# Re-timed weight splits, norms' powers and output gathering in a two-block hybrid kernel; scores of four 32-row heads gathered by one set of copies

## The diff under test

- Scores: the four 32-row heads of a unit are gathered by one set of seven copies of twice the width, the gathered scores have four buffers instead of two, and the split of the second key chunk goes from between the gathers to the levels stage behind them.
- Mixer's output: gates are applied by halves of columns, between half splits; the transposes of the gated mix are issued inside the last part of the wv product, which now ends bank by bank.
- Cross-attention: heads 2 and 3 leave their outputs in PSUM banks 4 and 5, and the first half of the wo product starts after the outputs of heads 0 and 1.
- Norms: the first layer's norm takes one power of four numbers instead of two powers one behind the other; in the layers and FFNs one half of a split goes ahead of the mean and the other behind the power; in an FFN the row is spread ahead of the third chunk. The last norm's squares are summed by 16 matmuls into PSUM instead of by VectorE.

```diff
-        pM = (area(7808, 2, P), area(8064, 2, P))
+        pM = [area(7808 + 256 * i, 2, P) for i in (0, 1, 2, 3, 0, 1, 2, 3)]
+        pM_quads = area(7808, 4, P)
...
+        CROSS_BANKS = (0, 1, 4, 5)
...
             def stat_col(k):
+                if k == N_LAST:
+                    for i in range(KT):
+                        if i % 2 == 0:
+                            pe.wait_ge(n_sq, stat_no(k) + i // 2)
+                        for t in range(TT):
+                            ins = pe.matmul(ps[:, stat_bank(k), t:t + 1], squares_of(k)[:, i, t * P:(t + 1) * P], ones[:],
+                                            start=i == 0 and t == 0, stop=i == KT - 1 and t == TT - 1)
+                    ins.then_inc(n_col, 1)
+                    return
...
             def square_rows(c0):
...
+                for k in range(6):
+                    chunk(c0 + k // 2, k % 2)
+                    for bank in range(4):
+                        ins = rows(k, bank)
+                    ins.then_inc(used, 1)
+                pe.wait_ge(sq_out, 4)
+                turn_mixed(0)
+                chunk(c0 + 3, 0)
+                chunk(c0 + 3, 1)
+                for bank in range(4):
+                    if bank == 3:
+                        turn_mixed(1)
+                    rows(6, bank)
+                    ins = rows(7, bank)
+                    if bank < 3:
+                        ins.then_inc(m["pe_vb"], 1)
+                ins.then_inc(used, 2)
...
                 up(1, 1, 5, lambda: stat_col(k_left))
-                up(2, 0, 6, lambda: stat_row(k_left))
+                stat_row(k_left)
+                up(2, 0, 6)
...
             attention(0, CROSS)
-            pe.wait_ge(at_ol, 4)
-            outputs(C_O, lambda k: None)
+            outputs(C_O, lambda k: pe.wait_ge(at_ol, 4 if k >= 4 else 2))
...
             def norm(k):
-                pool.wait_ge(n_ms, stat_no(k))
-                power(stat[:, RS + 2 * k:RS + 2 * k + 2] if k != N_MID else stat[:, RS + 18:RS + 20], ms_of(k), 2, n_rs)
-                if k == N_MID:
-                    pool.wait_ge(n_ms, stat_no(k, 1))
-                    power(stat[:, RS + 2 * k:RS + 2 * k + 2], ms_of(k), 2, n_rs)
+                pool.wait_ge(n_ms, norm_no(k))
+                at, n = (18, 4) if k == N_MID else (2 * k, 2)
+                power(stat[:, RS + at:RS + at + n], stat[:, MS + at:MS + at + n], n, n_rs)
...
                 sums(k)
+                dve.wait_ge(hi_done[0], c0 + 3 - 2 * n)
+                dve.tensor_tensor(w_lo[:, 0, 0:1024], raw[:, 0, 0:1024], w_hi[:, 0, 0:1024].bitcast(F32), ALU.subtract)
                 mean(k)
-                split_part(c0 + 2, 0, 3072, 0)
+                dve.wait_ge(n_rs, norm_no(k))
+                dve.tensor_tensor(w_lo[:, 0, 1024:2048], raw[:, 0, 1024:2048], w_hi[:, 0, 1024:2048].bitcast(F32), ALU.subtract).then_inc(lo_done[0], 1)
                 copy_row(k)
...
-            def picked(n):
-                dve.wait_ge(m["pe_sc"], n + 1)
-                if n >= 2:
-                    dve.wait_ge(m["pe_o"], n)
+            def picked(n, heads):
+                dve.wait_ge(m["pe_sc"], n + heads // 2)
+                if n >= 4:
+                    dve.wait_ge(m["pe_o"], n + heads // 2 - 3)
+                bank = score_banks(n)[0]
+                out, scores = pM[n] if heads == 2 else pM_quads, ps[:, bank:bank + heads]
...
-            for n, (u, h0) in enumerate(UNIT_PAIRS):
-                picked(n)
-                if u + 2 < len(UNITS) and (n + 1 == len(UNIT_PAIRS) or UNIT_PAIRS[n + 1][0] > u):
+            for u, (t, g) in enumerate(UNITS):
+                picked(PAIRS_TO[u - 1] if u else 0, 2 if g else 4)
+                if u + 2 < len(UNITS):
                     faded(u + 2)
-                if n == 2:
-                    split_now(C_K + 1)
...
             chunk_states(0)
+            split_part(C_K + 1, 1, chunk_size(C_K + 1), 0)
             for lev in range(5):
+                if lev == 1:
+                    split_part(C_K + 1, 1, chunk_size(C_K + 1), 1)
...
-                split_now(b + 2)
+                split_part(b + 2, b % 2, chunk_size(b + 2), 0)
                 mean(N_MID + 2 * l)
+                dve.wait_ge(n_rs, norm_no(N_MID + 2 * l))
+                split_part(b + 2, b % 2, chunk_size(b + 2), 1)
```

More of the change, by code:

```diff
@@ L326, in hybrid_two_block_kernel @@
             sem(n) for n in ("n_sq", "n_sum", "n_col", "n_ms", "n_rs", "n_row", "n_copied"))
-        h_hi, h_lo, bank_done, mid_rs = sem("h_hi"), sem("h_lo"), sem("bank_done"), sem("mid_rs")
+        h_hi, h_lo, bank_done = sem("h_hi"), sem("h_lo"), sem("bank_done")
         t_ps, t_hi, t_lo = sem("t_ps"), sem("t_hi"), sem("t_lo")
@@ L343, in hybrid_two_block_kernel @@
             "pool_rsB", "dve_qkB", "pe_zc", "act_zcd", "pe_gl", "dve_ll", "act_ll", "pe_dq", "act_dq", "dve_kd", "act_kd", "dve_g",
-            "act_gB", "pool_rope", "pe_qkA", "act_qkA", "pool_ktA", "pool_x0", "pe_rB", "act_rB", "pool_rB", "pe_kdT", "dve_kdT",
+            "act_gB", "pool_rope", "pe_qkA", "act_qkA", "pe_vb", "pool_ktA", "pool_x0", "pe_rB", "act_rB", "pool_rB", "pe_kdT", "dve_kdT",
             "pool_natB", "pe_tB", "dve_tB", "pool_kt", "pe_scA", "dve_pA", "pe_kkB", "dve_nB",
@@ L522, in rs_of @@
         def rs_of(k, t):
-            return stat[:, RS + 2 * k + t:RS + 2 * k + t + 1]
+            at = RS + (20 if k == N_MID else 2 * k) + t
+            return stat[:, at:at + 1]
         def mid_of(t):
@@ L533, in stat_bank, with norm_no @@
             return {N_X: 6, N_MEM: 7, N_Q: 6, N_FFN: 3, N_MID: 6, 5: 3, 6: 6, 7: 3, N_LAST: 4}[k]
+        def norm_no(k):
+            return k + 1
         def stat_no(k, second=0):
@@ L566, in unit @@
                         v=[[v_mem[:, b, (2 * h + d) * P:(2 * h + d + 1) * P] for b in range(2)] for d in range(2)],
-                        o=[ps[:, h, d * T + t * P:d * T + t * P + P] for d in range(2)],
+                        o=[ps[:, CROSS_BANKS[h], d * T + t * P:d * T + t * P + P] for d in range(2)],
                         mask=None, scale=-(256 ** -0.5))
@@ L672, in w, with turn_mixed @@
                         w_lo[:, slot, 0:n].rearrange("p (k c) -> p k c", c=cols))
-            def turn_mixed():
-                for i, q in enumerate(QUARTERS):
-                    pe.wait_ge(m["dve_on"], q // 2 + 1)
+            def turn_mixed(half):
+                pe.wait_ge(m["dve_on"], half + 1)
+                for i in (2 * half, 2 * half + 1):
+                    q = QUARTERS[i]
                     for j in range(4):
@@ L703, in stat_row @@
             def stat_row(k):
-                pe.wait_ge(n_rs, stat_no(k))
+                pe.wait_ge(n_rs, norm_no(k))
                 for t in range(TT):
@@ L755, in square_rows, with rows, output @@
             def square_rows(c0):
[L757 to L769, removed]
+                def rows(k, bank):
+                    t, half = bank // 2, bank % 2
+                    hi, lo = w(k // 2 % 2, 2048, D)
+                    return mm3(ps[:, bank, :], hT_hi[:, k, t * P:(t + 1) * P],
+                               hT_lo[:, k, t * P:(t + 1) * P], hi[:, k % 2, half * 512:half * 512 + 512],
+                               lo[:, k % 2, half * 512:half * 512 + 512], k == 0, k == KT - 1)
+                for k in range(6):
[15 more added lines that the diff above has]
+                ins.then_inc(used, 2)
+            def output(c0, k, parts=(0, 1), o_hi=None, o_lo=None, bank_free=None):
                 i, kk = k // 2, k % 2
@@ L776, in output @@
                 for j in range(4 * parts[0], 4 * parts[-1] + 4):
+                    if bank_free and j % 2 == 0:
+                        bank_free(j // 2)
                     ins = mm3(ps[:, j // 2, j % 2 * T:j % 2 * T + T], hi[:, kk, j * P:(j + 1) * P], lo[:, kk, j * P:(j + 1) * P],
@@ L782, in output, with outputs @@
                     ins.then_inc(used, 1)
-            def outputs(c0, ready):
+            def outputs(c0, ready, bank_free=None):
                 for k in range(KT):
                     ready(k)
-                    output(c0, k)
+                    output(c0, k, bank_free=bank_free if k == 0 else None)
             def column_chunk(c0, i, k_left, bank0=0):
@@ L1087, in unit_values @@
                     v = ZV + 256 + 64 * o
-                    ins = pe.matmul(ps[:, 7, 64 * o:64 * o + 64], pM[n % 2][:, h], z[:, t, v:v + 64], start=True, stop=True)
+                    ins = pe.matmul(ps[:, 7, 64 * o:64 * o + 64], pM[n][:, h], z[:, t, v:v + 64], start=True, stop=True)
                 ins.then_inc(m["pe_o"], 1)
@@ L1156, in chunk_inter @@
                 ins.then_inc(m["pe_inter"], 1)
-            chunk_states(0)
             for t in range(TT):
@@ L1163, in _ @@
                 ins.then_inc(m["pe_xB"], 1)
+                if t == 0:
+                    chunk_states(0)
             def lower(lev, b):
@@ L1267, in _ @@
             square_rows(C_V)
[L1268 to L1272, removed]
```

(95 more changed lines are left out.)

## The program it belongs to

```python
def reference(x, mem, ...):             # SEQ = MEM_LEN = 256, D_MODEL = 1024
    # first block: mixer of four groups, cross-attention, conv FFN
    h = x
    h = h + _hybrid_mixer(_rmsnorm(h, mix_norm_w), ...)  # retention, gated delta, 2 x gated linear
    h = h + _memory_cross_attn(_rmsnorm(h, xattn_norm_w), mem_n, wq, wk, wv, wo)  # 4 heads of 256
    h = h + _conv_ffn(_rmsnorm(h, ffn_norm_w), w_up, conv_w, w_down)              # D_FF = 2816
    x = _rmsnorm(h, final_norm_w)
    # second block: two layers
    for l in range(2):
        h = rms_norm(x, g_attn[l])
        z = h @ w_in[l]                 # then MLA, dilated and sparse attention, 16 heads of 64
        x = x + mix @ w_o[l]
        x = x + (silu(gate) * up) @ w_down[l]   # of rms_norm(x, g_ffn[l]), with a causal conv
    return rms_norm(x, g_final)
```

## The kernel as it stood

| what | before |
|---|---|
| time, median of 3 (range) | 1229.7 us (1224.37 to 1237.63) |
| the profiled execution's own time | 1233.33 us |
| its span | 1231.5 us |
| TensorE busy | 1164.9 us, 95% |
| VectorE busy | 880.6 us, 72% |
| ScalarE busy | 660.8 us, 54% |
| GpSimd busy | 88.4 us, 7% |
| granted TensorE clock, mean | 0.974 |

### Its profile

One profiled execution on the slowest core, in us unless ns is written; L12 is line 12 of the kernel. 1 busy time (PEld: TensorE's weight loads), 2 busy tenths in 40 slices (PEclk: granted clock), 3 DMA queues, 4 the chain that ended last, 5 costly groups with the idle time before them and its releaser, 6 DMA issues.

```text
span 1231.5 us, 22976 instructions
## 1 busy us (share of the span) xinstructions
PE 1164.9 (95%) x8942; PEld 1108.7 (90%) x8942; DVE 880.6 (72%) x1540; ACT 660.8 (54%) x1008; POOL 88.4 (7%) x79
## 2 busy tenths in 40 slices
PE   6999689998989999999999999999999999999996
PEld 6999588888989899999887899999999889999996
DVE  5765865366637787778597687888776876788876
ACT  5764123135536555556556665666565665566653
POOL 0064431020001000000000010000000000000000
PEclk9999779899989999999999999999999999999998
DMA  9542100254435555545431365555473224455541
GB/s 361 175 138 69 35 23 30 68 164 146 137 102 193 190 204 171 187 151 188 151 120 52 95 217 173 202 203 194 137 249 122 66 86 160 166 177 204 201 167 51
DMA packets 37680, 182.40 MB, mean 148 GB/s; under 512 B 4320, under 2 KB 4592, under 8 KB 29296
## 3 DMA queue, kind: packets, MB, share of 16 engines
q1 hardware_dynamic: 36896, 178.63, 42.7%
q0 software_dynamic: 720, 2.88, 0.6%
HBM read 180.45 MB, written 1.05 MB: 147 GB/s over the span
## 4 chain that ended last, share of the span: by engine, by line
PE 63%; issue 17%; DVE 14%; ACT 3%; DMA 1%; POOL 1%; DVEq 0%; ACTq 0%; POOLq 0%; SPq 0%
PE ps L660 17%; PE ps L661 16%; PE ps L662 16%; DVE w_lo L2011 5%; PE ps L1338 2%; ACT w_hi L1490 1%; PE ps L1364 1%; DMA raw<-in_ffn_b 1%; PE ps L1073 1%; PE ps L1351 1%; PE ps L1175 1%; DVE arena L2394 1%; PE ps L1186 1%; DVE hT_lo L2021 1%; PE ps L1185 1%
## 5 line engine op out<-in xcount | busy, mean ns | idle before, releaser
L2011 DVE TENSOR_TENSOR w_lo<-raw,w_hi 128x1024 fp32r<-128x1024 f32 (+4 forms) x243 | 383.3, 1587 | 90.5 <-ACT w_hi L1490 90.0
L660 PE MATMUL ps<-hT_hi,w_hi 128*128 128x256 f32 x1408 | 400.7, 285 | 15.4 <-DVE w_lo L2011 8.5
L661 PE MATMUL ps<-hT_lo,w_hi 128*128 128x256 f32 x1408 | 395.5, 281 | 0.0
L662 PE MATMUL ps<-hT_hi,w_lo 128*128 128x256 f32 x1408 | 395.4, 281 | 0.0
L1490 ACT ACTIVATE w_hi<-raw 128x1024 fp32r<-128x1024 f32 (+4 forms) x243 | 324.4, 1345 | 114.3 <-PE ps L662 97.3
L660 PEld LDWEIGHTS ps<-hT_hi,w_hi 128*128 128x128 f32 x1408 | 268.5, 191 | 22.8 <-DVE w_lo L2011 9.9
L662 PEld LDWEIGHTS ps<-hT_hi,w_lo 128*128 128x128 f32 x1408 | 269.4, 191 | 0.0
L661 PEld LDWEIGHTS ps<-hT_lo,w_hi 128*128 128x128 f32 x1408 | 268.7, 191 | 0.0
L660 PE MATMUL ps<-w_hi,hT_hi 128*128 128x378 f32 (+2 forms) x448 | 159.7, 356 | 15.6 <-DVE w_lo L2011 12.1
L660 PE MATMUL ps<-a_hi,w_hi 128*128 128x256 f32 x560 | 157.3, 281 | 3.8 <-DVE a_lo L2144 3.8
L662 PE MATMUL ps<-a_hi,w_lo 128*128 128x256 f32 x560 | 155.7, 278 | 0.0
(11 more groups left out here) (344 smaller groups left out, 1327.2 us busy)
## 6 DMA issues: line engine op xcount, KB each, us to landing
raw<-in_ffn_b SPq DMA_DIRECT2D x63, 1024.0 KB, 5.0
raw<-in_ffn_b SPq DMA_DIRECT2D x63, 512.0 KB, 5.0
raw<-in_win SPq DMA_DIRECT2D x32, 756.0 KB, 4.4
raw<-in_win SPq DMA_DIRECT2D x20, 776.0 KB, 5.9
raw<-in_wo SPq DMA_DIRECT2D x24, 512.0 KB, 4.0
raw<-in_wk SPq DMA_DIRECT2D x8, 512.0 KB, 3.8
raw<-in_wv SPq DMA_DIRECT2D x8, 512.0 KB, 4.5
raw<-in_wout SPq DMA_DIRECT2D x8, 512.0 KB, 4.7
```

Source lines behind the costliest of these rows:

```text
L660: pe.matmul(out, a_hi_, b_hi, start=start, stop=False)
L661: pe.matmul(out, a_hi_, b_lo, start=False, stop=False)
L662: return pe.matmul(out, a_lo_, b_hi, start=False, stop=stop)
L2011: dve.tensor_tensor(w_lo[:, slot, lo:hi], raw[:, slot, lo:hi], w_hi[:, slot, lo:hi].bitcast(F32), ALU.subtract).then_inc(lo_done[part], 1)
```

## Expected

TensorE was taken as busy 95% of the span, so only its waits and slow stretches could be won. The items summed to 15 us, 3.5 us of it clock; likeliest time 1215.5 us, range 1205 to 1226.

## Measured

New time over old: 0.9916, so faster.

The changed kernel takes 1217.22 us (median of 20 runs, 1212.32 to 1227.51) against 1229.41 us (1221.78 to 1237.63) before: ratio 0.9916, 95% interval 0.9894 to 0.9939, so about 10 us faster (the two medians lie 12.2 us apart). The time lies in the range forecast and close to the 1215.5 us named, but by the ratio the gain is a little under 1%, where over 1% had been given the greatest chance.

A forecast was written before the change was run, and what follows sets the result against it.

The forecast's parts named there:

- Cross-attention: Cross-attention and behind it: 3.2 us wait for the last low part goes, half of 3 us slow clock; together 4.5 us.
- Mix and wv: The 32 us from 270, TensorE idle 2.5 us: transposes inside the product win about 2 us.
- First layer's norm: First layer's start: the 1.9 us wait for its scale goes for the most part, 1.5 us.
- Last norm: End of the kernel: of the 3.4 us wait for sums, about 2 us goes.
- FFN heads: Norms in the FFNs: TensorE does not wait there and the split's second half comes later, so nothing is won.
- Scores: Scores and levels: VectorE sets the pace, 3 us together; shorter idle time may keep the clock up, counted 2 us.
- the 6.55 us that TensorE waited: Scores: TensorE's idle time, 2.61 us of it the split that now goes behind the gathers.
- the wider gather: Scores: one set of wider copies saves VectorE time, but next unit's scores wait for all four heads; counted 1 us.
- strongest way to end slower: Half splits waiting for a power and four-head gathers stall TensorE at FFNs and scores, clock falls earlier: 1236 us.

## Review

### Why the prediction's total was right, and its largest item wrong

**Main cause.** The kernel became about 10 us faster (ratio 0.9916, 0.9894 to 0.9939) because TensorE no longer waits at three places: behind cross-attention, between wv and w_out, and at the first layer's scale. In the profiled executions these places are 6.2, 2.8 and 3.7 us shorter, while the gated linear scores are 2.2 us longer. With only cross-attention changed the kernel took 0.9957 of the time before (0.9924 to 0.9991), 5.3 us less; with only the mixer's output and the norms changed 0.9959 (0.9917 to 1.0001), 5.0 us less; with only the scores changed 1.0013 (0.9976 to 1.0049), 1.6 us more. These add to 8.7 us less, against 10.3 us for the whole; each interval reaches 4 to 5 us either way. The second and third place have no run of their own, so their shares are those of the traces.

**Cross-attention: mechanism right, size low.** The prediction counted 3 us for a 3.2 us wait for the last low part and half of 3 us for the slow clock behind it, 4.5 us. The part alone shortened cross-attention from 19.53 to 16.07 us and the wo product behind it from 35.45 to 32.74 us, 6.2 us. The six microseconds behind the wait had run at a granted clock of 0.50 (the lower level, 1.2 GHz) with 28 matmuls; without the wait they ran at 1.00 (2.4 GHz) with 53. Halving the clock's share was the mis-sized step: 2.7 of the 3 us were won. The Trainium skill, "TensorE: Matmul & The Clock Gate", section "Part 1: The HAM clock gate", has the clock released by activity and throttled without it; by that rule, the traces agree here: the four kernels that kept the wait (the one before, and those with only the scores, only the moved split, or only the mixer's output and the norms changed) were slow behind it, and the three that lost it were not.

**Mix and wv: right.** Two microseconds were counted. The stretch from the first wv matmul to the first w_out matmul went from 26.58 to 23.74 us in the changed kernel, and to 24.06 us with the mix and the norms alone, because gates, half splits and transposes now run while TensorE has the last part of wv to do.

**First layer's norm: right mechanism, mis-sized.** One and a half of the 1.9 us wait were counted; the stretch went from 30.44 to 26.72 us, and did so with the mix and the norms alone. 1.9 us are the wait. The other 1.8 us are TensorE's own matmuls, 28.53 us busy at a granted clock of 0.94 before and 26.72 us at 1.00 after. Where the wait was kept this share came and went (28.91 us in one execution, 30.44 and 30.45 us in others), so that the wait causes it is not shown.

**Last norm: the failed step of the smaller kind.** Two microseconds were counted for summing squares by matmuls instead of by VectorE. From the last down matmul to the row it went from 5.35 to 4.77 us in the changed kernel, and to 6.00 us with the mix and the norms alone. The sums are 32 single-column passes of TensorE, 3.63 us in all, and after the last square (at 1202.49 us) they still ran until 1204.57 us, as the timeline of the changed kernel has it:

```profile
1199.97 2.52 ACT L1906 ACTIVATE z<-res 128x512 f32<-128x512 f32 x4 [1.36 <-DVE res L2114]
1200.94 3.63 PE L703 MATMUL ps<-ones,z 128*128 128x1 f32 x32
```

In the kernel where it lost, the granted clock was 0.57 in the stretch of 4.4 us that holds the later half of them. VectorE's additions were merely exchanged for nearly as long a chain.

**FFN heads: about right.** Nothing was counted; the first FFN's head took 14.40 instead of 14.79 us.

**Scores: the step that failed.** It was the largest item: 3 us for a shorter VectorE chain plus 2 us of clock. The stretch from the first score matmul to the end of the levels became 2.2 us longer (82.06 to 84.22 us). Two things were wrong in it.

First, the 6.55 us that TensorE waited ahead of the fourth of six units of scores was read as time to win. In two kernels with the very same code in this stretch (only cross-attention changed, only the mixer's output and the norms changed) that wait was 0.7 us, and the stretch up to the levels was nevertheless 42.05 and 42.01 us, against 43.87 us: the clock had fallen before the third unit there, at 128.2 and 128.5 us, and slower matmuls filled the time in which VectorE worked. The long wait belonged to an execution in which the clock stayed up until 136.1 us and in which VectorE's multiply ahead of the fourth unit took 2.56 us beside GpSimd instead of 0.95 us. Timelines of GpSimd and VectorE before, then VectorE and TensorE with only cross-attention changed:

```profile
132.40 1.82 POOL L1956 TENSOR_TENSOR arena<-arena 128x768 f32<-128x768 f32 x1 [0.25 <-PE ps L1075]
132.48 2.56 DVE L2381 TENSOR_TENSOR arena<-arena 128x768 f32<-128x768 f32 x1
```

```profile
131.91 0.95 DVE L2385 TENSOR_TENSOR arena<-arena 128x768 f32<-128x768 f32 x1
137.93 2.84 PE L1075 MATMUL ps<-arena 32*128 32x64 f32 x48 [0.68 <-DVE arena L2402]
```

For the multiply of 2.56 us: the Trainium skill, "SBUF — State Buffer", section "Who interferes with whom", has an instruction of VectorE with two SBUF inputs contend with one of GpSimd that reads SBUF; the trace agrees, as GpSimd's multiply of 1.82 us began at 132.40 us, right with VectorE's at 132.48 us.

Second, the wider gather was priced by VectorE's busy time. One set of copies for four heads takes 4.1 us where two sets took 2 x 2.7 us, but the first pair's values and the next unit's scores now wait for all of it. Two such waits went from 1.8 to 3.3 us, all three together from 5.3 to 8.3 us, while VectorE idled 3.3 us for the next scores right after the first. The prediction named this and counted the gain as 1 us; in the traces it was a loss of 4 to 5 us. With the split moved and pairs kept the stretch with the levels took 79.02 us, and 82.83 us once the wide gathers came with it (with four buffers and a later state product). With only the gathers put back to pairs, the changed kernel took 78.79 us there, against 84.22 us. Of these 5.4 us, 3.0 are the two waits, 1.7 the second unit's run at the lower clock, and 0.7 lie in the levels. The kernel's own time does not resolve it: 0.990 (0.9868 to 0.9932) with pairs, 0.9916 (0.9894 to 0.9939) with the wide gathers. The split's move by itself shortened the stretch from 82.06 to 79.02 us, but by only 1.8 or 1.9 us against the 80.84 and 80.90 us of two kernels with the same code there as before; the time of the kernel with that move alone showed no gain (0.9998, 0.9958 to 1.0039).

The prediction's strongest way to end slower was that half splits waiting for a power, and four-head gathers, make TensorE wait. The gathers did, in the scores; the FFN heads did not. The fall of the clock in the scores is not due to the gathers: with them the matmuls ran slow from the second of six units, and with pairs from the third in four executions and from the fourth in one.

That the total came out near is luck: gains behind cross-attention and at the first layer, larger than counted by 3.9 us, stood against the scores' shortfall of 7 us and the last norm's of 1.4 us. The items do add to 15 us, but taken off the 1229.7 us before they give 1214.7 us and not the 1215.5 us named. What is open: the clock's moment of falling in the scores was not controlled in any run, and the sizes of the parts in us are of one profiled execution each.

### What to carry to other kernels

A wait in one trace is time to win only if the work on either side keeps its speed: where the clock can fall, compare the length of the stage, not the wait. Merging copies helps an engine's busy time; before merging, ask who waits for the first half of the result. A short wait ahead of a long dense stretch costs more than itself when the clock falls in it (here 3.2 us of waiting cost another 1.3 to 2.7 us behind it), so such waits come first.

### What the runs showed of the hardware

At the full granted clock the same FFN loop has two paces. From its fourth step on, an FFN takes 8.16 or 8.48 us for each step, and which one it is differs between executions, and between FFNs of one execution. Windows of the changed kernel with gathers by pairs, its first and its third FFN:

```profile
460.00:520.00 60.00, 60.00 (x532) 60.00 (x531) 46.51 (x67) 34.45 (x45) 0.00 (x0) 1.00 0.58 200
1090.00:1150.00 60.00, 60.00 (x511) 60.00 (x511) 46.01 (x64) 33.00 (x43) 0.00 (x0) 1.00 0.53 184
```

The same 60 us hold 532 or 511 matmuls, TensorE busy throughout. Fifteen steps of 0.32 us are 4.8 us, about as much as either winning part of this change. The first FFN had the slower pace in the profiled execution before, not in that after, which is most of its 6.31 us (before, it also ran 3.4 us at the lower clock, behind a wait of 2.3 us); the cause of the pace wasn't found.

The clock can fall while TensorE is busy throughout. In all seven traces it fell 1.5 to 2.7 us after 32 single-column passes had begun that sum squares for the memory's norm; before, they began at 216.12 us and the clock fell at 218.0 us. Windows of the kernel before:

```profile
211.00:218.00 7.00, 7.00 (x56) 5.91 (x54) 1.46 (x4) 2.37 (x3) 0.00 (x0) 1.00 0.00 0
218.00:224.90 6.90, 6.90 (x34) 6.90 (x34) 0.16 (x1) 0.00 (x0) 0.72 (x1) 0.51 0.01 2
```

The last norm now uses the same kind of sum. No run separates the passes from the small matmuls ahead of them.
